# Decode attention steps in another order between the prompt's products of a decoder layer on eight cores

## Chip, cores and metric

The kernel runs on the 8 NeuronCores of one Trainium2 chip, the same program on each core with its own share of the data. The metric is the device time of one launch in microseconds (us), taken on the slowest core. Lower is better.

## What is computed

One decoder layer for a prompt of 1024 tokens and for 8 sequences of 8 new tokens that each have 4096 cached ones. The part that matters here is the mixer: one input projection gives queries, keys and values; the prompt attends to itself (three dilated groups, "B", and differential attention, "A"), and the new tokens attend to the paged cache:

```python
qa, ka, va, qb, kb, vb, ga, gb = project(rmsnorm(xs, mix_pre_norm[l]), w_in[l], pos_s)
k_past = cache_k[l, page_table].reshape(n_dec, past_len, A_HEADS, 2, HEAD_DIM)
v_past = cache_v[l, page_table].reshape(n_dec, past_len, A_HEADS, A_V)
oa = diff_finish(diff_attn_sample(qa, ka, va, k_past, v_past, lam), subln_w[l], lam_init, xs.dtype)
...
s_past = jnp.einsum('bqhce,bkhce->bchqk', q, k_past).astype(jnp.float32)
p = jax.nn.softmax(jnp.concatenate([s_past, s_new], axis=-1) * ATTN_SCALE, axis=-1)
a = p[:, 0] - lam * p[:, 1]
```

After it come the merge of the branches and a SwiGLU feed-forward block, which the change leaves alone.

## The kernel before

**Split of work.** Each core takes one block of 128 prompt tokens as its queries and one of the 8 decode sequences. It computes keys and values of all 1024 prompt tokens itself, section by section: sections 0 to 2 are the B groups, sections 3 to 6 pairs of A heads. Products with fp32 precision are made of three matmuls on a high and a low part of each operand. The weights of a chunk (keys or values of a section) are split into `p_whi` (ScalarE, L1019) and `p_wlo` (VectorE, L1208), in four slices, just when the last product of the chunk before them lets each slice go (`LAST_PRODUCTS`, `SPLITS_AT`).

**The list of steps.** `prompt_schedule` (L182) makes one list of steps, and every engine walks through the same list and does its part of each step, in order. So the place of a step in the list sets its place in every engine's queue. The steps, as (kind, number, piece):

- `k`, `v`: a product of the keys (six pieces in sections 3 to 6) or of the values (eight tiles) on TensorE, copied out by ScalarE (L1082, L1096); `rope_k`: the rotation of a k piece on VectorE (L1258 to L1263); `dec`, `sum`: the values of the new tokens; `turn_k`: the transposes of own keys.
- `score`, `exp`, `combine`, `turn_a`, `values`, `scale`: attention of one prompt unit (units 0 to 3 are B heads, 4 to 11 A heads): scores (L878, L886), mask and maximum on VectorE (L1357), exponential on ScalarE (L1129, L1134), transposes of the probabilities (L892, copied by ScalarE, L1121), product with the values (L901).
- `d_score g`, `d_turn g`, `d_values g`: the same for 256 cached tokens of the decode sequence, g from 0 to 15 (16 is for the new tokens). `d_score`: 16 matmuls (L918), reduction and running maximum on VectorE (L1402 to L1409), rescaling factor and exponential on ScalarE (L1144, L1148). `d_turn`: two transposes (L924), copied by VectorE (L1417). `d_values`: 16 matmuls (L937), copied by ScalarE (L1161), accumulated by VectorE (L1427, L1430).

**Shared buffers.** All products (`k`, `v`, `dec`, `sum`, `d_score`, `d_values` and so on) take turns in two PSUM tiles, `p_z0` and `p_z1`: product j may start when product j - 2 has been copied out. For a `d_score` that is when ScalarE's exponential has ended. All turns (`turn_k`, `turn_a`, `values`, `d_turn`) take turns in the same way in `p_t0` and `p_t1`. The pages of the cache lie in two buffers, filled in the order of the `d_score` and `d_values` steps (`duos`); GpSimd issues a load when the step two places before it in that order is done (L724).

**The order of the decode steps.** `past` lists them as score g, turn g - 1, values g - 1. `beside` spreads them evenly between the k and v products and the prompt's attention. `away_from_splits` then holds decode steps back while a split is under way: it is entered at a last product and left at the next `q`, `k`, `v` or `dec` that isn't a last one, and there all steps held back are put out together. Below, "head" is the start of a section's keys, "tail" the passage from its keys to its values.

Of the kernel before, what the change touches and what calls it, by code (L numbers as in the profile page):

```python
# [171 lines left out]
def last_of(chunk):  # L172

    kind, s = chunk
    return ("k", s, 2 * len(pieces_of(s)) - 1) if kind == KEY else ("v", s, len(tiles_of(s)) - 1)


LAST_PRODUCTS = [last_of(c) for c in SPLIT_ORDER[1:]]
# [3 lines left out]
def prompt_schedule():  # L182
# [27 lines left out]
    def past(first, last):  # L210

        steps = []
        for g in range(first, last):
            steps.append(("d_score", g, 0))
            if g > 0:
                steps += [("d_turn", g - 1, 0), ("d_values", g - 1, 0)]
        return steps

    def beside(one, other):
# [27 lines left out]
    def away_from_splits(steps):  # L247


        out, late, splitting = [], [], False  # L250
        for step in steps:
            if step[0] in ("q", "k", "v", "dec", "sum"):
                out.append(step)
                if step[0] != "sum":
                    splitting = step in LAST_PRODUCTS
                    if not splitting:
                        out, late = out + late, []
            elif splitting and step[0] in ("d_score", "d_turn", "d_values"):
                late.append(step)
            else:  # L260
                out.append(step)
        return out + late

    def scaled_in_time(steps):
# [18 lines left out]
    def squares(first, last):  # L283
        return [("square", k, 0) for k in range(first, last)]
    steps = [("first", 0, 0), ("q", 0, 0)] + squares(3, 4) + [("q", 0, 1)] + squares(4, 5)
    steps += [("k", 1, 0)] + squares(5, 6) + [("k", 1, 1)] + squares(6, 8) + [("q", 1, 0), ("q", 1, 1), ("mean", 0, 0)]
    steps += [("k", 2, 0), ("k", 2, 1), ("table", 0, 0)]
    steps += rotations(0) + [("index", 0, 0), ("rope_q", 0, 0)] + rotations(1) + [("rope_q", 1, 0)] + rotations(2)
    steps += queries(2) + values(0) + queries(3) + values(1) + queries(4) + values(2) + queries(5) + queries(6)
    steps += away_from_splits(beside(beside(keys(NG) + values(NG), attend(range(BH))), past(0, 5)))  # L290
    spread = (5, 9, 13, D_STEPS + 1)
    for pair in range(AH // 2):
        units = [BH + 2 * pair, BH + 2 * pair + 1]
        if pair < AH // 2 - 1:
            section = NG + pair + 1
            steps += away_from_splits(beside(beside(keys(section) + values(section), attend(units)),
                                             past(*spread[pair:pair + 2])))
        else:
            steps += finish(*units)
# [1640 lines left out]
```

## Time and profile before

| what | value |
|---|---|
| time, median of 3 runs (lowest, highest) | 661.47 us (657.9, 676.9) |
| profiled execution, device time | 656.59 us |
| its span on the slowest core, core 7 | 654.8 us |
| spans of the 8 cores | 642.5 to 654.8 us |
| mean granted TensorE clock of core 7 | 0.970 |
| VectorE, ScalarE and GpSimd busy on core 7 | 268.6, 197.2 and 76.6 us |
| HBM traffic over the span | 195 GB/s |

The span runs from the first to the last instruction of a core. The profile has one record for each instruction; idle time ahead of one is put down to what released it, as far as semaphore events show it, and is called "issue" where they show nothing. A matmul's end is modelled, so neighbouring rows of TensorE overlap a little (by 0.07 to 0.25 us). Some matmul records are missing.

### The profile page before, as it was taken

The page shows a single profiled execution, that of the slowest core. Times are in us where ns is not written, and L with a number is a line of the kernel's source. Part 1 is how long each engine was busy: PE and PEld are TensorE (multiplying, and loading weights), DVE is VectorE, ACT ScalarE, POOL GpSimd, SP SyncE. Part 2 cuts the span into 40 slices and gives each one's busy share as a digit, 9 for nine tenths or more (in the row PEclk, how much of TensorE's full clock was granted, in tenths as well). Part 3 has the DMA queues.
Part 4 walks back from the last instruction along what each step waited for, and adds up shares of the span by engine and source line. Part 5 has one row for each costly group of instructions (what it writes and reads, how often), then busy time and mean ns, then how long its engine had stood idle before and what let it go on. Part 6 is the DMA issues. An engine that isn't in the chain of part 4 may idle for free. (4 is left out here: it accounts for less than half of the span.)

```text
span 654.8 us, 11682 instructions; the slowest of 8 cores (642.5 to 654.8 us)
## 1 busy us (share of the span) xinstructions
PE 598.5 (91%) x4762; PEld 539.6 (82%) x4762; DVE 268.6 (41%) x666; ACT 197.2 (30%) x432; POOL 76.6 (12%) x106
## 2 busy tenths in 40 slices
PE   3969998889889999899989998989998799999995
PEld 2969987877769888797879787977888699999995
DVE  2654694353621277226550557033524432222002
ACT  3654332232432332423341424314332210001110
POOL 2300020021121242312221122000000000000000
PEclk9987998989999999899999999989998899999998
DMA  7853343763247466964562333049965568888980
GB/s 199 228 198 130 129 137 139 229 221 99 65 130 226 142 203 190 251 199 178 186 230 81 128 129 129 19 137 324 275 224 183 218 204 286 289 285 284 290 295 34
DMA packets 35477, 123.18 MB, mean 188 GB/s; under 512 B 6576, under 2 KB 10192, under 8 KB 32432
## 3 DMA queue, kind: packets, MB, share of 16 engines
q1 hardware_dynamic: 25664, 83.27, 38.6%
q0 software_dynamic: 9760, 39.16, 19.6%
q8 instruction: 38, 0.62, 0.4%
q14 instruction: 15, 0.12, 0.1%
HBM read 119.91 MB, written 7.96 MB: 195 GB/s over the span
## 5 line engine op out<-in xcount | busy, mean ns | idle before, releaser
L842 PE MATMUL p_z<-p_whi,h_hi 128*128 128x256 f32 x336 | 98.6, 293 | 1.1 <-DVE p_wlo L1208 1.0
L842 PE MATMUL p_z<-p_wlo,h_hi 128*128 128x256 f32 x336 | 95.0, 283 | 0.0
L842 PE MATMUL p_z<-p_whi,h_lo 128*128 128x256 f32 x336 | 94.9, 282 | 0.0
L1644 PE MATMUL m_b<-m_h,ring 128*128 128x136 f32 x704 | 84.6, 284 | 3.9 <-DVE m_h L1759 3.9
L1644 PEld LDWEIGHTS m_b<-m_h,ring 128*128 128x128 f32 x704 | 84.1, 194 | 4.3 <-issue 4.0
L829 PE MATMUL p_z<-h_hi,p_whi 128*128 128x344 f32 (+1 forms) x224 | 75.4, 336 | 9.4 <-ACT p_qT L1072 5.0
L829 PE MATMUL p_z<-h_hi,p_wlo 128*128 128x344 f32 (+1 forms) x224 | 72.9, 325 | 0.0
L829 PE MATMUL p_z<-h_lo,p_whi 128*128 128x344 f32 (+1 forms) x224 | 72.9, 325 | 0.0
L842 PEld LDWEIGHTS p_z<-p_whi,h_hi 128*128 128x128 f32 x336 | 64.0, 191 | 8.4 <-issue 3.3
L842 PEld LDWEIGHTS p_z<-p_whi,h_lo 128*128 128x128 f32 x336 | 64.1, 191 | 0.0
L842 PEld LDWEIGHTS p_z<-p_wlo,h_hi 128*128 128x128 f32 x336 | 64.0, 191 | 0.0
L829 PEld LDWEIGHTS p_z<-h_hi,p_whi 128*128 128x128 f32 x224 | 44.7, 200 | 14.4 <-issue 8.8
L724 POOL DMA_INDIRECT p_pages<-cache_v,p_rows x32 | 30.3, 946 | 183.3 <-PE p_z L937 120.2
L1208 DVE TENSOR_TENSOR p_wlo<-p_raw,p_whi 128x512 fp32r<-128x512 f32 x56 | 36.5, 687 | 35.1 <-ACT p_whi L1019 34.8
L1096 ACT ACTIVATE p_val<-p_z,p_rstd 128x256 f32<-128x256 f32 x42 | 19.8, 471 | 89.3 <-PE p_z L842 85.1
L724 POOL DMA_INDIRECT p_pages<-cache_k,p_rows x32 | 31.5, 984 | 120.8 <-PE p_z L918 65.1
L829 PEld LDWEIGHTS p_z<-h_hi,p_wlo 128*128 128x128 f32 x224 | 44.7, 200 | 0.0
L829 PEld LDWEIGHTS p_z<-h_lo,p_whi 128*128 128x128 f32 x224 | 44.6, 199 | 0.0
L1019 ACT ACTIVATE p_whi<-p_raw 128x512 fp32r<-128x512 f32 x56 | 34.1, 627 | 29.1 <-DMA p_raw<-w_sections 17.2
L1657 PE MATMUL m_b<-m_hid,ring 128*128 128x136 f32 x352 | 40.9, 279 | 0.0
L1657 PEld LDWEIGHTS m_b<-m_hid,ring 128*128 128x128 f32 x352 | 40.8, 190 | 0.0
L1357 DVE CUSTOM_DVE_ANT_0 p_prob<-p_scores,p_mask 128x1024 f32<-128x1024 f32 (+1 forms) x20 | 24.9, 1275 | 25.9 <-PE p_scores L886 16.8
(250 smaller groups left out, 846.6 us busy)
## 6 DMA issues: line engine op xcount, KB each, us to landing
ring<-w_own SPq DMA_DIRECT2D x94, 512.0 KB, 5.1
p_raw<-w_sections SPq DMA_DIRECT2D x20, 1024.0 KB
old_win_sample<-state_win POOLq DMA_DIRECT2D x8, 512.0 KB
p_pages<-xT SPq DMA_DIRECT2D x4, 516.0 KB, 13.3
b_kT<-win_kT SPq DMA_DIRECT2D x1, 1664.0 KB, 16.0
p_kT<-xT SPq DMA_DIRECT2D x2, 516.0 KB, 8.1
p_prob<-xT SPq DMA_DIRECT2D x2, 516.0 KB, 12.9
p_raw<-win_v SPq DMA_DIRECT2D x1, 1024.0 KB, 18.2
```

What stands on the lines that cost most here:

```text
L724: pool.indirect_dma_start(pages[l % RING_A][:, j, :], None, src[:, :], bass.IndirectOffsetOnAxis(rows[:, g:g + 1], 0)).then_inc(s_page[l % ...
L829: mm = nc.tensor.matmul(z[:, 0:cols.stop - cols.start], a[:, k, half * P:(half + 1) * P], b[:, k, cols], start=(k == 0 and part_ == 0), st ...
L842: mm = nc.tensor.matmul(z[:, 0:CW], a[:, k, tok], b[:, k, :], start=(k == 0 and part_ == 0), stop=(k == KT - 1 and part_ == 2))
L1019: nc.scalar.activation(w_hi[:, ks, :], w_raw[l % 2][:, ks, :], ACT.Copy).then_inc(s_whi, 1)
L1096: nc.scalar.activation(val[buf][:, at, :], z[:, 0:CW], ACT.Copy, scale=rstd[:, t:t + 1]).then_inc(s_evac, 1)
L1208: nc.vector.tensor_tensor(w_lo[:, ks, :], w_raw[l % 2][:, ks, :], w_hi[:, ks, :].bitcast(F32), ALU.subtract).then_inc(s_wlo, 1)
L1357: nc.vector.tensor_tensor_reduce(prob[:, cols], banks[:, cols], mask[:, 0:w], 1.0, NEG, ALU.add, ALU.max, s[:, MAX + c:MAX + c + 1]).then_ ...
L1644: mm = nc.tensor.matmul(out, w[:, k * P:(k + 1) * P], h2[:, k, :], start=(k == 0), stop=(k == KT - 1))
L1657: mm = nc.tensor.matmul(out, w[:, k * P:(k + 1) * P], hid[:, f, :], start=(f == 0), stop=(f == FB - 1))
```

## The change

It does two things in `prompt_schedule`. In `past`, the turn of g - 1 now stands ahead of score g and no longer behind it; values g - 1 stays behind score g. In `away_from_splits`, a step held back is no longer put out with all others at the first product after the split: one is put out behind each `k`, `v`, `rope_k`, `turn_a` or `values` step, and while any is held back, further decode steps queue up behind it, so that their own order stays.

```diff
@@ -211,9 +211,11 @@
 
         steps = []
         for g in range(first, last):
+            if g > 0:
+                steps.append(("d_turn", g - 1, 0))
             steps.append(("d_score", g, 0))
             if g > 0:
-                steps += [("d_turn", g - 1, 0), ("d_values", g - 1, 0)]
+                steps.append(("d_values", g - 1, 0))
         return steps
 
     def beside(one, other):
@@ -249,16 +251,15 @@
 
         out, late, splitting = [], [], False
         for step in steps:
-            if step[0] in ("q", "k", "v", "dec", "sum"):
-                out.append(step)
-                if step[0] != "sum":
-                    splitting = step in LAST_PRODUCTS
-                    if not splitting:
-                        out, late = out + late, []
-            elif splitting and step[0] in ("d_score", "d_turn", "d_values"):
+            decode = step[0] in ("d_score", "d_turn", "d_values")
+            if step[0] in ("q", "k", "v", "dec"):
+                splitting = step in LAST_PRODUCTS
+            if decode and (splitting or late):
                 late.append(step)
             else:
                 out.append(step)
+            if late and not splitting and step[0] in ("k", "v", "rope_k", "turn_a", "values"):
+                out.append(late.pop(0))
         return out + late
 
     def scaled_in_time(steps):
```

The change moves instructions on every engine. Line numbers of the changed kernel are one higher from there on. Three places follow.

VectorE at the head of section 5, before. Row one closes decode score 9; the four ISA rows and the one behind them are the mask and maximum of prompt unit 6, the next four the rotation of k piece 0, the last row the copy of decode turn 8:

```order
L1409 TENSOR_SCALAR p_dst<-p_dmax 128x1
L1357 ISA p_prob,p_st0<-p_scores,p_mask 128x1024
L1357 ISA p_st0 128x1
L1357 ISA p_prob,p_st0<-p_scores,p_mask 128x1024
L1357 ISA p_st0 128x1
L1360 TENSOR_SCALAR p_st0<-p_st0 128x2
L1258 STREAM_SHUFFLE p_swapped<-p_kT0 128x344
L1260 TENSOR_TENSOR p_swapped<-p_swapped,p_tab 128x344
L1261 TENSOR_TENSOR p_kT0<-p_kT0,p_tab 128x344
L1263 TENSOR_TENSOR p_kT0<-p_kT0,p_swapped 128x344
L1417 COPY p_dkeep<-p_t0 128x256
```

The same place of the changed kernel:

```order
L1418 COPY p_dkeep<-p_t0 128x256
L1358 ISA p_prob,p_st0<-p_scores,p_mask 128x1024
L1358 ISA p_st0 128x1
L1358 ISA p_prob,p_st0<-p_scores,p_mask 128x1024
L1358 ISA p_st0 128x1
L1361 TENSOR_SCALAR p_st0<-p_st0 128x2
L1259 STREAM_SHUFFLE p_swapped<-p_kT0 128x344
L1261 TENSOR_TENSOR p_swapped<-p_swapped,p_tab 128x344
L1262 TENSOR_TENSOR p_kT0<-p_kT0,p_tab 128x344
L1264 TENSOR_TENSOR p_kT0<-p_kT0,p_swapped 128x344
L1403 TENSOR_REDUCE p_dst<-p_z0 128x1
L1407 TENSOR_TENSOR p_dmax<-p_dmax,p_dst 128x1
```

The copy of turn 8 has moved ahead of the prompt's score, and the reduction of decode score 9 behind the score and the rotation.

ScalarE at the tail of section 5, before. The first row is the split of the values' weights, then come the copies of the last k piece and of `dec`, the two operations of decode score 11, the exponentials of prompt unit 7, and the copies of v piece 0 (`p_val0`), of `sum` and of decode values 10 (`p_dval`):

```order
L1019 ACTIVATE p_whi<-p_raw0 128x512 x4
L1082 ACTIVATE p_kT0<-p_z0 128x344
L1102 ACTIVATE p_decpart<-p_z1 128x256
L1144 ACTIVATE p_dst<-p_dmax,p_dst 128x1
L1148 ACTIVATE p_dprob1,p_dst<-p_z0,p_dst 128x256
L1134 ACTIVATE p_prob,p_st1<-p_prob,p_st1 128x1024 x2
L1096 ACTIVATE p_val0<-p_z1,p_rstd 128x256
L1107 ACTIVATE vnA<-p_z0,p_rstd 8x256
L1161 ACTIVATE p_dval<-p_z1 128x256
```

The same place of the changed kernel, up to the copies of turn_k (`p_kown`, `p_kdec`):

```order
L1020 ACTIVATE p_whi<-p_raw0 128x512 x4
L1083 ACTIVATE p_kT0<-p_z0 128x344
L1103 ACTIVATE p_decpart<-p_z1 128x256
L1135 ACTIVATE p_prob,p_st1<-p_prob,p_st1 128x1024 x2
L1097 ACTIVATE p_val0<-p_z0,p_rstd 128x256
L1108 ACTIVATE vnA<-p_z1,p_rstd 8x256
L1097 ACTIVATE p_val0<-p_z0,p_rstd 128x256
L1145 ACTIVATE p_dst<-p_dmax,p_dst 128x1
L1149 ACTIVATE p_dprob1,p_dst<-p_z1,p_dst 128x256
L1114 ACTIVATE p_kown<-p_t0 128x256
L1115 ACTIVATE p_kdec<-p_t0 8x256
```

The two operations of decode score 11 have moved behind the copies of v pieces 0 and 1.

TensorE in section 3, behind k piece 1, before: the turns of prompt unit 0 (L892) with decode turn 0 (L924) among them:

```order
L829 MATMUL p_z1<-h_lo,p_whi 128x344
L892 MATMUL p_t1<-ident,p_prob 128x128 x4
L892 MATMUL p_t0<-ident,p_prob 128x128 x4
L924 MATMUL p_t1<-ident,p_dprob0 128x128 x2
L892 MATMUL p_t0<-ident,p_prob 128x128 x2
L829 MATMUL p_z0<-h_hi,p_whi 128x344
```

The same place of the changed kernel:

```order
L893 MATMUL p_t0<-ident,p_prob 128x128 x4
L893 MATMUL p_t1<-ident,p_prob 128x128 x4
L919 MATMUL p_z1<-p_pages1,qsA 32x256 x8
L893 MATMUL p_t0<-ident,p_prob 128x128 x2
L830 MATMUL p_z0<-h_hi,p_whi 128x344
```

Decode turn 0 is gone from there (it now stands ahead of k piece 1), and decode score 1 stands in its place.

## Rows read from the trace of the kernel before

**Rows 1.** The page: busy time by engine; granted clock in 40 slices.
```profile
PE 598.5 (91%) x4762; PEld 539.6 (82%) x4762; DVE 268.6 (41%) x666; ACT 197.2 (30%) x432; POOL 76.6 (12%) x106
...
PEclk9987998989999999899999999989998899999998
```

**Rows 2.** Waits of TensorE, 133 to 433 us: total, times, longest.
```profile
PE p_z L937 <- ACT p_val L1096: 5.2, 3, 1.7
PE p_z L829 <- DVE p_wlo L1208: 4.5, 1, 4.5
PE p_t L892 <- ACT p_aT L1121: 3.2, 2, 2.7
PE p_z L937 <- issue: 2.9, 3, 1.0
PE p_t L892 <- DVE p_dkeep L1417: 1.2, 1, 1.2
PE p_t L924 <- ACT p_aT L1121: 0.9, 1, 0.9
```

**Rows 3.** Timeline of TensorE, head of section 5: start, length, idle before.
```profile
297.66 1.07 PE L918 MATMUL p_z<-p_pages,qsA 128*32 128x256 f32 x16
298.66 1.99 PE L886 MATMUL p_scores<-p_kT,p_qT 64*128 64x512 f32 x8
...
305.73 1.07 PE L937 MATMUL p_z<-p_pages,p_dkeep 128*32 128x256 f32 x16 [0.95 <-issue]
```

**Rows 4.** Timeline of VectorE at the same head.
```profile
298.80 0.42 DVE L1402 TENSOR_REDUCE p_dst<-p_z 128x1 f32<-128x256 f32 x1 [3.38 <-PE p_z L918]
...
299.45 0.15 DVE L1409 TENSOR_SCALAR p_dst<-p_dmax 128x1 f32<-128x1 f32 x1
300.69 1.23 DVE L1357 CUSTOM_DVE_ANT_0 p_prob<-p_scores,p_mask 128x1024 f32<-128x1024 f32 x1 [1.09 <-PE p_scores L886]
...
303.21 0.55 DVE L1258 STREAM_SHUFFLE p_swapped<-p_kT 128x344 f32<-128x344 f32 x1
...
305.21 0.42 DVE L1417 COPY p_dkeep<-p_t 128x256 f32<-128x256 f32 x1
```

**Rows 5.** Timeline of TensorE, tail of section 5.
```profile
330.10 1.05 PE L918 MATMUL p_z<-p_pages,qsA 128*32 128x256 f32 x16
...
336.62 1.07 PE L937 MATMUL p_z<-p_pages,p_dkeep 128*32 128x256 f32 x16 [1.74 <-ACT p_val L1096]
...
340.58 0.27 PE L866 MATMUL p_t<-ident,p_kT 128*128 128x128 f32 x1
```

**Rows 6.** Timeline of ScalarE at the same tail.
```profile
333.19 0.29 ACT L1144 ACTIVATE p_dst<-p_dmax,p_dst 128x1 f32<-128x1 f32 x1 [2.46 <-DVE p_dst L1409]
...
336.11 0.46 ACT L1096 ACTIVATE p_val<-p_z,p_rstd 128x256 f32<-128x256 f32 x1
...
341.22 0.38 ACT L1113 ACTIVATE p_kown<-p_t 128x256 f32<-128x256 f32 x1
...
341.76 0.57 ACT L1121 ACTIVATE p_aT<-p_t 128x512 f32<-128x512 f32 x1
```

**Rows 7.** Timeline of TensorE in section 3, last turn_a of unit 1.
```profile
171.33 0.44 PE L892 MATMUL p_t<-ident,p_prob 128*128 128x128 f32 x2 [1.21 <-DVE p_dkeep L1417]
```

**Rows 8.** Timeline of ScalarE at the head of section 5, end of decode score 9.
```profile
300.19 0.19 ACT L1148 ACTIVATION_READ_ACCUMULATOR p_dprob<-p_z,p_dst 128x1 f32 x1
```

**Rows 9.** Timeline of VectorE at the tail, first row behind the split.
```profile
330.04 0.54 DVE L1258 STREAM_SHUFFLE p_swapped<-p_kT 128x344 f32<-128x344 f32 x1
```

**Rows 10.** Last page load: timeline of GpSimd; window (last two: DMA share, GB/s).
```profile
400.99 0.94 POOL L724 DMA_INDIRECT p_pages<-cache_v,p_rows  x1 [5.47 <-PE p_z L918]
...
406.00:407.00 1.00, 0.83 (x16) 0.41 (x16) 0.96 (x2) 0.58 (x2) 0.00 (x0) 1.00 0.31 127
```

**Rows 11.** Windows; third number from the right is the clock. Core 7, then core 0.
```profile
267.00:270.00 3.00, 3.00 (x16) 3.00 (x15) 0.61 (x2) 0.09 (x1) 2.40 (x3) 0.50 1.51 337
...
168.00:171.00 3.00, 3.00 (x13) 3.00 (x12) 0.30 (x1) 1.01 (x2) 0.00 (x0) 0.50 0.00 0
```

## Prediction

> **What bounds the kernel now.** I read the page first: TensorE is busy for 598.5 of 654.8 us, 91% of the span, and no other engine passes 41% [rows 1]. So the time is TensorE's own work plus its waits, and a change that only reorders can win no more than the waits in the part that it touches. That part runs from about 133 us (first k product of section 3) to about 433 us (last v product). The view of waits for this stretch is therefore the one that matters [rows 2]: on the slowest core TensorE waits 5.2 us in 3 places for the copy of a v product, 2.9 us in 3 places for something that the profile calls "issue", 3.2 + 1.2 + 0.9 us around the transposes of the probabilities, and 4.5 us at its start for a weight split. The last lies ahead of every moved step and stays. Each other wait falls in one of three places.
>
> *Heads.* At the start of the keys of sections 4, 5 and 6 the decode values step waits 0.95 us. In section 5 it is ready at 304.78 and starts at 305.73 [rows 3]. What it waits for is VectorE's copy of the turned probabilities, which ends at 305.21 + 0.42 = 305.63 [rows 4]. On VectorE that copy stands behind the score pass of the prompt unit (from 300.69) and behind the rotation of a k piece (from 303.21).
>
> *Tails.* At the change from keys to values of the same sections the decode values step waits 1.74 us [rows 5]. It needs the copy of v piece 0, which ScalarE starts only at 336.11, since the exponential of decode score 11 (from 333.19) and the two of the prompt unit stand ahead of it [rows 6]; that decode exponential is itself late because VectorE was busy.
>
> *Section 3.* There are waits of 0.88, 0.47, 1.21 and 2.73 us. The first three hang on d_turn standing between the transposes turn_a in the two PSUM tiles that all turns share: the third is the 1.21 us that turn_a waits for VectorE's copy of d_turn 1 [rows 7]; the first is the 0.88 us that d_turn 0 waits for a copy on ScalarE [rows 2].
>
> **The change, part by part.** Nothing is added or removed: the same steps, instructions and DMAs are issued, so the sum holds waits only. Everything else is priced at nothing because TensorE's own rows are the same.
>
> *Section 3.* Once d_turn leads its score, no d_turn stands between two turn_a of units 0 and 1, and the three waits go: 0.88 + 0.47 + 1.21 = 2.56 us [rows 2, 7]. Two small ones come. turn_a of unit 0 now comes about 0.2 us before VectorE has finished "combine". And v piece 1 uses the PSUM tile of decode score 3, which now stands only about 1.2 us ahead (a sum and two transposes); the score needs 0.80 us of VectorE (298.80 to 299.60) and 0.78 of ScalarE (to 300.38) before the tile is free [rows 4, 8], so some 0.5 us. Net -1.9 us. The 2.73 us wait I leave as it is: only four of the eight cores have it, and nothing in their rows tells me its source.
>
> *Heads, three times.* d_turn 8 and its copy now go ahead of the score pass, so that wait ends. But decode score 9 moves behind the prompt's score, and values step 8 uses the same PSUM tile (it is two products later), so it waits for score 9's exponential. Worked out for section 5: the prompt score starts about 0.7 us earlier and ends near 299.95 (298.66 + 1.99 less 0.7 [rows 3]). VectorE then runs the score pass, 2.5 us (300.69 to 303.2), the rotation, 2.0 (303.21 to 305.21), and the reduction of score 9, 0.80 [rows 4]: 305.25. ScalarE adds 0.78 [rows 8]: 306.05, and 0.1 us later values starts. TensorE is ready at 304.78 as before. The wait becomes 1.4 us in place of 0.95: +0.4 each.
>
> *Tails, three times.* After the last k piece, decode score 11 and d_turn 10 no longer stand ahead of v piece 0. They were cover for the weight split, so I looked at what is left: values, dec, 2.9 us in all. VectorE ends the split by 330.04, where its next work begins [rows 9], and TensorE comes to v piece 0 where decode score 11 starts now, at 330.10 [rows 5]. The cover is just enough; if it fell short, each slice of the split would cost its length, about 0.7 us. ScalarE has no decode exponential ahead of the prompt's, so the v copy follows the product at once and the 1.74 us go. Late next is turn 11: its PSUM tile is free when ScalarE has copied turn_k, which stands behind the exponential of score 11. TensorE from 330.10, with 3.1 us for a v piece (values 10 ends at 337.69, turn_k starts behind v 1 at 340.58 [rows 5]) and 0.4 to 0.6 for a turn or a sum: v 0 to 333.3, turn 10 and sum to 334.2, v 1 to 337.25, score 11 to 338.3, turn_k, turn_a and values 10 to 340.2. VectorE and ScalarE: 338.35 + 0.80 + 0.78 = 339.93, then the two turn_k copies, 0.54 us (341.22 to 341.76) [rows 6]: 340.5. So 0.35 us. Net -1.4 each.
>
> *Page loads.* POOL issues the pages of a step when the step two places before it in the same queue is done. From the end of score 11 to score 12 there lie now turn_k, turn_a, values 10, turn 11 and its wait, two v pieces and a turn_a, by the durations above 9.1 us; before, turn 10, v 0, sum, values 10 with its wait, v 1, turn_k and turn_a lay there, about 10.4. The last page load is issued from 400.99, and its traffic dies out between 406 and 407 [rows 10]: about 6 us after the decode score that released it. It stays hidden by 3 us.
>
> *The clock.* The granted clock reads 0.50 from 267 to 270 us, right behind the 1.74 us wait that ended at 265.57; on core 0 it reads 0.50 from 168 to 171, behind the waits of 0.47 and 1.21 us [rows 11]. 0.50 is 1.2 GHz, 1.00 is 2.4. Read core by core, five cores drop so behind one of the 1.74 us waits (5 of 24) and three behind the pair in section 3; none of the 24 waits of 0.95 us is followed by a drop. On core 7 the price is 3 x 0.50 = 1.5 us. With the wait gone I take the drop as gone: -1.5 us. The Trainium skill says of this (TensorE: Matmul & The Clock Gate, "What's actually happening") that the throttled state is the default and that recent activity of TensorE releases it. By that rule the shorter waits also return clock; without it the sum would stop at the waits. The rule also speaks against the change, since the head's wait grows.
>
> **Sum.** -1.9 (section 3) + 3 x (0.4 - 1.4) (heads and tails) = -4.9; with the clock -6.4 us. The profiled execution took 656.6 us (span 654.8 and 1.8 around it), which becomes 650.2. The median of the runs shown is 661.5, 4.9 above it; against that median I forecast 655.
>
> **Rivals.**
> A. *The new waits give most of it back.* The head's wait of 1.4 us lies between one that never drops the clock (0.95) and one that did in 5 of 24 cases (1.74). If it does as often as the tails did, the 1.5 us are not won; if it does at two heads of the slowest core, 3 us more are lost: -4.9 + 3 = -1.9, so 657 to 660. For it: the wait is certain if my VectorE order holds. Against it: TensorE is fully busy for 4 us ahead of it, while the tails' wait follows small steps.
> B. *More is won.* If ScalarE and VectorE have gaps enough that no new wait arises, all 2.56 + 3 x (0.95 + 1.74) = 10.6 us and the 1.5 of the clock go, 649; with the 2.73 us wait of section 3 too, 646. Against it: the head's chain is in plain rows.
> C. *Slower: pages come late for scores 8 and 12* (16 needs none). Place: the v pieces of sections 4 and 5, where the distance has shrunk to 9.1 us. It decides when a load lands later than that; to pass +2% (13 us) it must cost 18 us over two places, a landing 18 us after its release, against about 6 seen. Now two loads follow within 2 us, so some stretching is real, but not so much. Time: above 675.
> D. *Nothing changes*, because TensorE's waits only move to the next engine in line: 661. My working of the tails speaks against it: there ScalarE has time to spare once the decode exponential is out of its way.
>
> **Numbers.** Forecast (3.5 to 9 us won) 0.60; A 0.18; B 0.10; D 0.09; C 0.03. The range goes from B without the last wait to D: 649 to 662. A measurement of this kernel tells about 2% from no change, which is 13 us. Only the far end of B passes that on the fast side, 0.06; only C on the other, 0.03; within 2%: 0.91.
>
> **What would show it.** Right: in the tails the decode values step starts with no wait for the v copy, and a wait under 0.5 us stands at the next turn; in the heads it waits about 1.4 us, for ScalarE's d_prob and not for VectorE's copy; turn_a of units 0 and 1 don't wait; the spans fall by 5 to 6 us on all cores, and the waits between 133 and 433 us from 17.9 to about 13 us. Wrong: waits at a decode score for a DMA (C), clock below 1.00 behind the heads (A), or v piece 0 waiting for the split.

## The result and the profile after

The changed kernel took 651.13 us, median of 4 runs (649.55 to 670.27); the kernel before, in the same comparison, 659.68 us, median of 4 (657.85 to 676.9). The ratio is 0.990, 95% interval 0.986 to 0.993. Ratios leave out executions that were disturbed by a lower clock on one die, medians do not, so ratios carry the verdicts here. The forecast was 655 us, 649 to 662, "within 2%"; both the median and the ratio lie inside it. The profiled execution took 651.39 us (span 649.6, on core 2) where that of before took 656.6 (span 654.8, on core 7).

The page of the changed kernel, its busy time and its granted clock by slices, beside [rows 1]:

```profile
PE 600.6 (92%) x4762; PEld 539.9 (83%) x4762; DVE 268.4 (41%) x666; ACT 196.8 (30%) x432; POOL 77.8 (12%) x106
...
PEclk9887998979999999999999999989998899999998
```

TensorE is the bound as before, and its busy time did not fall (600.6 us on this core, 598.5 on the slowest of before). The gain is idle time. The waits of TensorE on the slowest core, from 131 to 423 us (us in total, times, longest), to be read against [rows 2]:

```profile
PE p_z L830 <- DVE p_wlo L1209: 3.8, 1, 3.8
PE p_z L938 <- ACT p_dprob L1149: 3.7, 3, 1.2
PE p_z L843 <- ACT p_dprob L1149: 1.0, 1, 1.0
PE p_t L925 <- ACT p_kdec L1115: 0.6, 3, 0.2
PE p_z L938 <- ACT p_val L1097: 0.5, 1, 0.5
PE p_t L893 <- DVE p_st L1369: 0.4, 1, 0.4
PE p_z L843 <- ACT p_val L1097: 0.3, 1, 0.3
```

The 5.2 us for a v product's copy and the waits around the transposes are gone. The decode values step at the heads now waits for `p_dprob`, 1.2 us each. The five rows behind it are new small waits, 2.8 us in all.

The slowest core differs between the two profiled runs, so I added up TensorE's rows on every core, from the start of decode score 0 to the end of the last v product ("the stretch"; the wait for the weight split lies ahead of it). Means over the eight cores:

| us | before | forecast | after |
|---|---|---|---|
| section 3, turns and v piece 1 | 2.56 | 0.7 | 1.12 |
| section 3, turn_a wait of up to 2.73 on cores 4 to 7 | 1.15 | 1.15 | 0 |
| three heads | 2.86 | 4.2 | 3.72 |
| three tails | 5.22 | 1.05 | 0.63 |
| a v piece in section 6 | 0 | 0 | 0.32 |
| values 2 and score 8, nearly all page loads | 0 | 0 | 0.81 |
| all waits | 11.79 | 7.1 | 6.60 |
| stretch | 291.9 | | 286.4 |

The stretch shrank by 5.6 us, of which 5.2 are waits. On the slowest cores it went from 293.3 to 286.25 us, 7.05 less, but the decode steps of core 2 started 1.1 us later than those of core 7 had (140.1 against 139.0), and what follows took 0.7 us longer: 5.2 in all, as the spans say. Core by core the stretch fell by 3.2 to 7.9 us. The spans hide that, since the cores start their decode steps at 131.7 to 141.1 us in one run and at 133.5 to 140.1 in the other: they moved by anything from -11.7 to +4.9 us, -4.5 in the mean.

**Heads.** Head of section 5 on core 2, VectorE, then ScalarE, then TensorE (start, length, idle before); before, this was [rows 3, 4]:

```profile
299.25 0.52 DVE L1264 TENSOR_TENSOR p_kT<-p_kT,p_swapped 128x344 f32<-128x344 f32 x1
299.69 0.42 DVE L1403 TENSOR_REDUCE p_dst<-p_z 128x1 f32<-128x256 f32 x1
```

```profile
300.72 0.46 ACT L1149 ACTIVATE p_dprob<-p_z,p_dst 128x256 f32<-128x256 f32 x1
```

```profile
301.32 1.07 PE L938 MATMUL p_z<-p_pages,p_dkeep 128*32 128x256 f32 x16 [1.24 <-ACT p_dprob L1149]
```

The chain is the one forecast: the rotation, then the reduction of decode score 9, then its exponential, then values 8. The wait is 1.24 us in all 24 places (within 0.01 us).

**Tails.** Tail of section 5 on core 2, TensorE and ScalarE, beside [rows 5, 6]:

```profile
332.59 1.07 PE L919 MATMUL p_z<-p_pages,qsA 128*32 128x256 f32 x16
...
334.62 1.07 PE L938 MATMUL p_z<-p_pages,p_dkeep 128*32 128x256 f32 x16
335.90 0.44 PE L925 MATMUL p_t<-ident,p_dprob 128*128 128x128 f32 x2 [0.21 <-ACT p_kdec L1115]
```

```profile
328.36 0.19 ACT L1135 ACTIVATION_READ_ACCUMULATOR p_prob<-p_prob,p_st 128x1 f32 x1
328.92 0.47 ACT L1097 ACTIVATE p_val<-p_z,p_rstd 128x256 f32<-128x256 f32 x1 [0.36 <-PE p_z L843]
```

ScalarE now waits for the v product, no longer the other way round, and the values step starts at once. The late one is the next turn, 0.21 us.

**Page loads.** What was not forecast: on core 7 decode score 8 waits for its pages. TensorE from the step that frees the page buffer, and GpSimd's issues:

```profile
259.08 1.07 PE L919 MATMUL p_z<-p_pages,qsA 128*32 128x256 f32 x16
...
270.40 0.85 PE L919 MATMUL p_z<-p_pages,qsA 128*32 128x256 f32 x12 [1.49 <-DMA p_pages<-cache_k,p_rows]
```

```profile
260.46 0.96 POOL L725 DMA_INDIRECT p_pages<-cache_k,p_rows  x1 [11.84 <-PE p_z L919]
261.69 0.94 POOL L725 DMA_INDIRECT p_pages<-cache_k,p_rows  x1 [0.27 <-issue]
262.64 0.55 POOL L732 DMA_DIRECT2D old_win_sample<-state_win  x1
263.46 1.11 POOL L725 DMA_INDIRECT p_pages<-cache_v,p_rows  x1 [0.27 <-issue]
```

Score 7 ends at 260.15 and score 8 is ready at 270.40 - 1.49 = 268.91, so the load has 8.8 us. It was there 10.2 us after the release. In the same queue, right behind it, goes one of the copies of the sliding windows' state, 512 KB. Values step 2 shows the same on core 7: 6.6 us from its release, the pages there after 7.6, a wait of 0.94.

**Clock.** In the kernel before, 9 drops to 0.50 lay in the stretch over the eight cores (2, 1, 1, 1, 0, 1, 2, 1 by core) [rows 11]. In the changed kernel there is none on any core. If the waits are subtracted from the stretch, TensorE's own work before was 278.5 us on the core without a drop, 279.9 to 280.0 on the five with one, 281.45 on the two with two: a drop costs 1.45 us. After, with none, it is 279.7 to 279.8 on every core. So the order itself costs 1.2 us of TensorE's time, and the mean account is -5.2 (waits) - 1.6 (nine drops over eight cores) + 1.2 = -5.6.

Three of the nine drops lie behind the pair of waits of 0.47 and 1.21 us in section 3, five behind a tail, and one, on core 6, behind the turn_a wait, 2.27 us there. Behind the stretch nothing has changed: the first product of the next stage waits some 2 us on some cores, and two of eight cores drop behind it in either run.

Part of the 1.2 us stands in the rows of what follows a decode turn. Core 3 at the tail of section 4, before and after:

```profile
252.68 0.44 PE L924 MATMUL p_t<-ident,p_dprob 128*128 128x128 f32 x2
252.87 0.36 PE L842 MATMUL p_z<-p_whi,h_hi 128*128 128x256 f32 x1
```

```profile
252.94 0.38 PE L925 MATMUL p_t<-ident,p_dprob 128*128 128x128 f32 x2
253.25 0.60 PE L860 MATMUL p_z<-p_decpart,p_decsum 128*8 128x256 f32 x2
```

From the start of the turn to the start of what follows it is 0.19 us where that is a product of the prompt, 0.31 where it is a sum or a score. Seven turns per core have such a follower now, one had before. Summed over all kinds of neighbours by their median distance, such changeovers account for about 0.7 us, an estimate; the other 0.5 I could not assign.

### The profile page after: what moved, and what is told of

Read it like the earlier page. It is cut to its first block and busy times, and to the rows that moved or that the text cites. A ratio compares the mean times of both kernels' runs of the same rounds, so it can differ in the third digit from the quotient of the medians.

```text
span 649.6 us, 11682 instructions; the slowest of 8 cores (639.5 to 649.6 us)
## 1 busy us (share of the span) xinstructions
PE 600.6 (92%) x4762; PEld 539.9 (83%) x4762; DVE 268.4 (41%) x666; ACT 196.8 (30%) x432; POOL 77.8 (12%) x106
## 5 line engine op out<-in xcount | busy, mean ns | idle before, releaser
L725 POOL DMA_INDIRECT p_pages<-cache_v,p_rows x32 | 31.6, 988 | 134.8 <-PE p_z L919 68.1
## 6 DMA issues: line engine op xcount, KB each, us to landing
b_kT<-win_kT SPq DMA_DIRECT2D x1, 1664.0 KB, 15.4
p_prob<-xT SPq DMA_DIRECT2D x2, 516.0 KB, 12.8
```

Source lines behind the costliest of these rows:

```text
L725: pool.indirect_dma_start(pages[l % RING_A][:, j, :], None, src[:, :], bass.IndirectOffsetOnAxis(rows[:, g:g + 1], 0)).then_inc(s_page[l % ...
```

## The experiments

All kernels compute the whole reference; only the order of steps differs. The stretch and the waits in it are means over the eight cores of one profiled run, as above; the three runs of the whole change differ by 0.6 us in it. Each ratio is taken against the kernel before on the same chip, and chips differ: the kernel before has a median of 672.58 us on the chip on which the two halves of the change first ran and 656.02 on that of the last comparison. No ratio here lies beyond 2% by its whole interval.

| kernel | ratio (95%) | stretch | waits |
|---|---|---|---|
| before | 1 | 291.9 | 11.8 |
| the whole change, again | 0.992 (0.986 to 0.998) | 285.9 | 6.2 |
| the whole change, a third time | 0.993 (0.990 to 0.996) | 286.5 | 6.7 |
| turns ahead alone | 0.988 (0.985 to 0.992) | 286.0 | 6.0 |
| turns ahead alone, again | 0.991 (0.988 to 0.994) | 285.7 | 5.9 |
| release one by one alone | none | 295.0 | 12.8 |
| release all at once | 0.996 (0.993 to 0.999) | 290.8 | 10.9 |
| exponential first | 0.999 (0.991 to 1.007) | 288.2 | 7.7 |
| exponential last | 0.999 (0.991 to 1.007) | 290.7 | 10.9 |
| scores ahead too | 0.982 (0.979 to 0.985) | 284.8 | 4.5 |
| turns and scores ahead | 0.988 (0.980 to 0.996) | 283.4 | 3.6 |
| turns and scores ahead, again | 0.990 (0.987 to 0.993) | 283.4 | 3.6 |
| copies later | none | 287.3 | 7.2 |

### The two halves of the change

**Turns ahead alone** is only the edit in `past`; the rule for held steps is the old one.

```diff
+            if g > 0:
+                steps.append(("d_turn", g - 1, 0))
             steps.append(("d_score", g, 0))
             if g > 0:
-                steps += [("d_turn", g - 1, 0), ("d_values", g - 1, 0)]
+                steps.append(("d_values", g - 1, 0))
```

> The first part of the change alone: the turn of g - 1 stands ahead of score g, and steps held back by a split are still put out all at once behind dec. My theory: this part wins only in section 3, where turn_a no longer waits for d_turn (2.56 us of waits go, 0.36 and about 0.5 come); in the heads it costs 0.3 us each (1.24 in place of 0.95, for score g's exponential); in the tails the 1.74 us wait of the decode values step for the v copy stays, three times, and with it drops of the granted clock to about 0.5 behind some of these waits on most cores. Sum against the kernel before: about -1 us, ratio 0.998. Rival: the order of turn and score is what wins, also in the tails; then the tails' wait is gone here and the ratio is near that of the whole change, 0.990.

Measured: 664.22 us against 672.58, ratio 0.988 (0.985 to 0.992). The expectation missed badly: this half gives all that the whole change gives. The waits of core 0, from 135 to 425 us:

```profile
PE p_z L939 <- ACT p_dprob L1150: 3.7, 3, 1.2
PE p_t L926 <- ACT p_kdec L1116: 0.9, 3, 0.3
PE p_z L844 <- ACT p_dprob L1150: 0.5, 1, 0.5
PE p_t L894 <- DVE p_st L1370: 0.3, 1, 0.3
PE p_z L844 <- ACT p_val L1098: 0.3, 1, 0.3
```

The 1.74 us waits of the tails are absent, although decode score and turn stand ahead of v piece 0 as before. ScalarE at the tail of section 4, core 3, tells why:

```profile
250.45 1.14 ACT L1136 ACTIVATE p_prob<-p_prob,p_st 128x1024 f32<-128x1024 f32 x1
...
251.59 1.14 ACT L1136 ACTIVATE p_prob<-p_prob,p_st 128x1024 f32<-128x1024 f32 x1
...
253.55 0.46 ACT L1150 ACTIVATE p_dprob<-p_z,p_dst 128x256 f32<-128x256 f32 x1
...
254.71 0.47 ACT L1098 ACTIVATE p_val<-p_z,p_rstd 128x256 f32<-128x256 f32 x1 [0.61 <-PE p_z L844]
```

The prompt's exponentials now run ahead of the decode one. In the schedule the step `exp` of the prompt stood between the decode score and the decode turn; when these two change places, `exp` ends up ahead of the score. In the kernel before, the decode exponential stood first and waited for VectorE's late reduction, with everything else behind it [rows 6].

**Release one by one alone** is only the edit in `away_from_splits`, with the turns behind the scores.

> The second part alone: the turn stays behind its score's successor, steps held back are released one at a time. My theory: the tails' 1.74 us wait for the v copy goes, but without the turn ahead the score comes first and v piece 1 stands right behind a sum, so it waits about 1 us for that score's exponential, a net of -0.7 per tail; section 3 keeps 0.88, 0.47 and 1.21, heads keep 0.95. With a tail wait near 1 us the clock drops become rarer. Sum: -2 to -3.5 us, ratio about 0.996. Rival: the release alone carries the whole gain (-6 us, 0.990), and the turn's place doesn't matter.

Measured: two runs of about 674 us (profiled: 674.45), too few for a ratio, beside a median of 672.58 for the kernel before. The expectation, 2 to 3.5 us won, missed: it is not faster, and its stretch is 3.1 us longer, 1.0 of it waits and 2.1 TensorE's own work, with nine clock drops in both. What the 2.1 us are I could not assign. The first waits of core 7:

```profile
PE p_z L841 <- ACT p_dprob L1147: 3.8, 3, 1.3
PE p_z L936 <- issue: 2.9, 3, 1.0
PE p_z L917 <- DMA p_pages<-cache_k,p_rows: 2.6, 2, 2.0
PE p_z L936 <- DMA p_pages<-cache_v,p_rows: 1.2, 1, 1.2
PE p_t L891 <- DVE p_dkeep L1416: 1.2, 1, 1.2
```

The tails' wait has moved to v piece 1 (1.3 us, for the decode exponential), as expected, and three waits of section 3 stay. Not expected was that pages come late for values 2 and for scores 8 and 12, 2.9 us in the mean over the cores.

**Release all at once** is the whole change, but with all held steps put out together behind v piece 0.

```diff
             if late and not splitting and step[0] in ("k", "v", "rope_k", "turn_a", "values"):
-                out.append(late.pop(0))
+                out, late = out + late, []
```

> The whole change, but the steps held back are put out together at the first k, v, rope, turn_a or values step behind the split, so turn 10, score 11 stand behind v 0 and values 10 behind the sum. It tells what one at a time is worth against merely holding them back until the v product. My theory: values 10 then waits for score 11's exponential, about 1.2 us in each tail in place of 0.21 at the next turn; against the changed kernel +3 us, ratio to before 0.994. Rival: only the place of the release behind v 0 matters; then no wait above 0.3 us in the tails and 0.990.

Measured: 0.996 (0.993 to 0.999), near what was expected. At the tails the values step waits for the decode exponential, which the v piece alone did not give time for (core 7, section 4):

```profile
257.01 1.07 PE L938 MATMUL p_z<-p_pages,p_dkeep 128*32 128x256 f32 x16 [1.29 <-ACT p_dprob L1149]
```

So a release one at a time is needed only because the new rule holds back the score and turn in the first place.

### Is it ScalarE's order?

Two kernels exchange only the decode score and the step `exp` at the three tails. **Exponential first** is the kernel before with `exp` ahead of the score; **exponential last** is turns ahead alone with `exp` behind it. The step `exp` has work for ScalarE only, so no other engine's order changes. The edit of the first is below; the second looks for the same pair the other way round.

```diff
+        for i in range(2, len(out)):
+            if (out[i - 1][0], out[i][0]) == ("d_score", "exp") and "dec" in (out[i - 2][0], out[i - 3][0]):
+                out[i - 1], out[i] = out[i], out[i - 1]
```

> The kernel before with one exchange at each of the three tails: the prompt's exponential is issued ahead of the decode score instead of behind it, which changes only ScalarE's order; the turns stand behind the scores as before. Theory: the 1.74 us wait is an order of ScalarE, where the decode exponential waits for VectorE's late reduction and the prompt's two exponentials and the v copy wait behind it. Then the wait falls to 0.1 to 0.3 us, and no clock drop follows in the tails: -4.7 us of waits, about -5.5 with the clock, 0.992. The 0.88, 0.47, 1.21 and 0.95 us waits stay. Rival: the wait comes from where the decode score and turn stand on TensorE; then 1.74 us stay and the ratio is 1.00.

> Turns ahead alone, with the opposite exchange at the three tails: the decode score ahead of the prompt's exponential, as in the kernel before. By the same theory the wait at the decode values step returns, at 1.9 to 2.1 us (the reduction comes 0.3 us later behind the end of dec than in the kernel before, since the copy of the turn stands ahead of it), 3 times, some of them with a clock drop behind: +5.5 to +7 us on the turns ahead, ratio 0.997. Rival: having the turn ahead of the score is itself what ends the wait; then it stays at 0.2 us and the ratio is 0.988.

Exponential last: the wait is back at 1.70 to 1.78 us (forecast 1.9 to 2.1) in all 24 places, ratio 0.999. Core 3, ScalarE, then TensorE:

```profile
257.51 0.45 ACT L1158 ACTIVATE p_dprob<-p_z,p_dst 128x256 f32<-128x256 f32 x1
...
259.09 1.13 ACT L1144 ACTIVATE p_prob<-p_prob,p_st 128x1024 f32<-128x1024 f32 x1
...
260.22 0.46 ACT L1106 ACTIVATE p_val<-p_z,p_rstd 128x256 f32<-128x256 f32 x1
```

```profile
260.73 1.07 PE L947 MATMUL p_z<-p_pages,p_dkeep 128*32 128x256 f32 x16 [1.71 <-ACT p_val L1106]
```

Exponential first: the waits of the tails fall to between 0 and 0.44 us. Both waits thus follow the order of two operations on ScalarE, wherever the turn stands. The ratio is nevertheless 0.999 (0.991 to 1.007) and not 0.992. Its slowest core, 2:

```profile
PE p_z L926 <- DMA p_pages<-cache_k,p_rows: 3.0, 1, 3.0
PE p_z L945 <- issue: 2.9, 3, 1.0
PE p_t L900 <- DVE p_dkeep L1425: 1.2, 1, 1.2
```

With the tail 1.7 us shorter, score 8 comes 8.8 us behind the end of score 7, where it had 10.4 before (11.9 on the two cores with a clock drop in between), and waits 0.3 to 3.05 us for its pages on six of the eight cores. Also ten clock drops lie in its stretch, where before had nine. Core 5, behind the waits of 0.47 and 1.21 us in section 3 (third number from the right is the clock):

```profile
171.00:174.00 3.00, 3.00 (x13) 3.00 (x12) 0.69 (x1) 1.19 (x2) 0.00 (x0) 0.50 0.00 0
```

All eight cores drop there in this run; three did in [rows 11]'s run, and six in that of release one by one, with the same waits. The other two drops lie behind page waits of 1.85 and 3.05 us. The stretch is still 3.7 us shorter in the mean, which the interval cannot show. So it is the waits that tie the tails to ScalarE's order; that this kernel's whole time gains by it is not shown.

### The heads

**Scores ahead too** is the whole change, and at the heads the decode score g goes right behind turn g - 1, ahead of the prompt's score, as it stood before. **Turns and scores ahead** is the same function on top of turns ahead alone.

```diff
+            turned = ("d_turn", step[1] - 1, 0)
+            if step[0] == "d_score" and turned in out:
+                at = out.index(turned) + 1
+                if any(s[0] == "score" for s in out[at:]):
+                    out.insert(at, step)
+                    continue
```

> The whole change, and in the three heads decode score g moves right behind decode turn g - 1, ahead of the prompt's score. My theory of the heads: the 1.24 us wait is VectorE's queue (score pass and rotation ahead of the reduction of decode score g); with the reduction ahead of the pass the wait goes to 0 in all three heads and nothing else waits, so -3.7 us against the changed kernel: ratio to before about 0.984. Rival: the wait moves on, since the prompt's score, its exponential and turn_a now come 1 us later: then turn_a of that unit waits about 1 us behind k 2, and the ratio stays at 0.989.

> Turns ahead alone (old rule for steps held back by a split), and at the heads of sections 4, 5 and 6 the decode score too ahead of the prompt's score. The three head waits of 1.24 us should go as they did with the whole change, and 0.47 us at k piece 2 come in their place: -2.3 us. There should be no wait for a page load, since scores 8 and 12 and values step 2 keep their old distances: stretch 283.7 us, waits 3.5 us, ratio 0.984. Rival: page loads have nothing to do with distance; then values step 2 waits 0.2 to 1.3 us on some cores here as well.

Measured: 0.982 (0.979 to 0.985) and 0.988 (0.980 to 0.996). The three waits of 1.24 us go in both, and three of 0.47 us at a k piece come, which the first of the two expectations did not have. Turns and scores ahead, core 7, from 135 to 425 us; its first row, 2.1 us at a product behind the stretch, is left out:

```profile
PE p_z L844 <- ACT p_kT L1097: 1.4, 3, 0.5
PE p_t L939 <- ACT p_kdec L1129: 0.9, 3, 0.3
PE p_z L952 <- ACT p_val L1111: 0.6, 3, 0.2
PE p_z L857 <- ACT p_dprob L1163: 0.5, 1, 0.5
PE p_t L907 <- DVE p_st L1383: 0.4, 1, 0.4
PE p_z L857 <- ACT p_val L1111: 0.3, 1, 0.3
```

There is no wait for a page load on any core. The heads' wait of the change is thus the price of moving the score behind the prompt's score, and some two thirds of it can be avoided. The 0.982 does not make scores ahead too the better of the two: it was run on one chip only, its stretch is the longer one (284.8 against 283.4 us), and it does wait for pages (0.2 to 1.75 us, at values 2 or score 8).

### The page loads

**Copies later** is the whole change, with the copies of the sliding windows' state starting 8 page loads later (`SHIFT_AFTER` 18 in place of 10), behind the load for score 9.

> The changed kernel, with the copies of the sliding windows' state (512 KB each, issued between page loads by the same queue) starting 8 page loads later, behind the load for decode score 9 instead of at score 5. Theory: score 8 waits 0.2 to 1.5 us on most cores for pages because only 8.8 us lie between the end of score 7, which releases its page buffer, and its own start, and because its load, which takes 10 us there against 6 at the end of the stretch, shares the queues with these copies. Then score 8 waits on no core here, and score 12, as close to its release and now beside the copies, waits some 0.2 to 1.5 us instead. Rival: the load is slow there for another reason (weights, or the second page load right behind it); then the wait at score 8 stays.

Measured in one run: score 8 waits on two cores (0.98 and 1.02 us), where it waited on four to six in the three runs of the whole change. Score 12, which now has a copy behind its load, waits 1.25 us on one core, where it waited on none of 24. Both lean towards the copies making a load slower, but it is no clean answer. Values step 2, whose load stands ahead of all copies in either kernel, waits for its pages on six cores here and on three or four in the runs of the whole change, so counts move by as much with no cause that was touched; and without the copies score 8's load is still late on two cores.

What is clean is the distance from the end of score 7 to the point at which score 8 could start:

| distance, us | kernels | cores on which score 8 waits for pages |
|---|---|---|
| 7.2 | release one by one | 7 of 8 |
| 8.8 | the whole change, three runs | 14 of 24 |
| 8.8 | exponential first; scores ahead too; copies later | 6, 3 and 2 of 8 |
| 10.4 to 11.9 | before | 0 of 8 |
| 13.5 | release all at once | 0 of 8 |
| 15.4 to 17.1 | turns ahead alone and turns and scores ahead, two runs each; exponential last | 0 of 40 |

At score 12 the whole change has the same 8.7 us and never waits (24 places), while release one by one, with 7.2, waits on seven of eight cores, 0.17 to 1.93 us. So the load lands sooner there than at score 8.

### One chip for three orders

> The changed kernel once more, on the same chip as the kernel with the turns ahead alone (which took 0.988 of before). Theory now: the second half of the change, holding steps back and releasing them one at a time, is worth nothing beside the first half, since the stretch from the first decode score to the last v product took 286.4 us on average over the cores here and 286.0 there: ratio 0.988 to 0.990. Rival (my prediction's account of the tails): the release is what takes the 1.74 us waits away, so the whole change must beat its first half by some 3 us: 0.984.

> Turns ahead alone and the decode scores ahead of the prompt's at the heads, once more: 3.6 us of waits in the stretch where the kernel before has 11.8 and turns ahead alone 6.0. Ratio to before 0.983, and 2.5 us under turns ahead alone in the same call. Rival: TensorE's own changeovers eat it, as they did part of the gain of the change; then it is 1 us or less under it.

> Turns ahead alone, once more, now on the same chip as the whole change: 0.988, within 1 us of the whole change. Rival (the release of held steps has a worth of its own): 3 us behind the whole change.

> The whole change once more, beside the two others on one chip: 0.989, within 1 us of turns ahead alone, and slightly behind it if anything, since only the whole change waits for page loads (0.2 to 1.5 us at values step 2 and score 8). Rival: 3 us ahead of turns ahead alone.

The first repeat of the whole change came to lie on another chip than turns ahead alone, so it could not be compared with it: 0.992 (0.986 to 0.998). Side by side on one chip: the kernel before 656.02 us, the whole change 650.45, turns ahead alone 647.96, turns and scores ahead 647.63. Their ratios are 0.993 (0.990 to 0.996), 0.991 (0.988 to 0.994) and 0.990 (0.987 to 0.993). The rule for held steps has no worth of its own beside the turns ahead; if anything it costs a little, since of these two only the kernel with it waits for pages. The last gain was expected larger: per core it is there, stretch 283.4 against 285.7 and mean span of the eight cores 639.3 against 641.3 us in the profiled runs, but the slowest core of a run is the one that started late or lost time behind the stretch (core 0 here, which starts its decode steps at 138.65 us where the mean is 134.7), and the medians differ by 0.3 us. Turns and scores ahead, and scores ahead too, have the shortest stretches; both are at least as fast as the two kernels of this case.

## Why the prediction was right, and where it was not

**The bound and the places** held: heads, tails and section 3 are where the time came from, and rival D (nothing moves) fell with the tails.

**Section 3, -1.9 us.** The three waits went, 2.56 us. The two small ones came larger: turn_a 0.36 in place of 0.2, v piece 1 0.5 us on four cores and 1.0 to 1.1 on the others in place of 0.5. Two things were missed. Leaving the 2.73 us wait "as it is" was wrong: at turn_a it is gone, 1.15 us in the mean over the cores and all 2.73 on what was the slowest core. Behind the second half microsecond at v piece 1 on four cores lies a shorter pause of VectorE at the same page loads (last section). And values step 2 had lost its distance to the step that frees its pages, from 8.7 us on cores 0 to 3 (11.5 on core 7, the long wait included) to 6.6 to 7.3, which costs 0.45 us in the mean.

**Heads, +0.4 us each.** The mechanism held link by link; the size was +0.29 (1.24 in place of 0.95, where 1.4 was forecast).

**Tails, -1.4 us each.** 1.74 went and 0.21 came: -1.53. The cover for the weight split was enough, as worked out. The stated reason, that ScalarE has no decode exponential ahead of the prompt's, is what exponential first and last confirm. But the prediction read it as the work of holding the score and turn back. The exchange of turn and score does it alone; my expectation for that half then repeated the error. The order of the steps on TensorE was read closely; where the step `exp`, whose work is ScalarE's, stood between them was not.

**Page loads, "hidden by 3 us".** This step failed. The distance was worked out well, 9.1 us against 8.7 measured at score 12 and 8.8 at score 8. The landing was taken as 6 us from the last load, at 401 us [rows 10]. At score 12 the load was indeed always there in time; at score 8 it took 10.2 us on core 7. That is rival C at small size: up to 1.5 us, not 18.

**"Everything else is priced at nothing because TensorE's own rows are the same."** This step failed too: the same rows with new neighbours cost TensorE 1.2 us, 0.7 of it at changeovers.

**Clock, -1.5 us.** A drop costs 1.45 us and none is left in the stretch. Rival A's drops behind the heads did not come: none follows any of the 72 waits of 1.24 us in the three traces of the whole change. The nine drops of before were one run's draw, though: the waits of section 3 alone brought three, six or eight in three runs, so the 1.5 us are a forecast that another run of the kernel before could have missed. The Trainium skill (TensorE: Matmul & The Clock Gate, "What's actually happening") has the full clock as something that TensorE's recent activity releases; the trace agrees in that every drop to 0.50 in the stretch lies behind a wait, but not every wait is followed by one.

**The sum.** Waits fell by 5.2 us in the mean over cores where 4.7 were forecast (the table's -1.86, +1.34 and -4.17; the prediction's terms, rounded, gave 4.9), helped by the wait not counted on and hurt by the pages. With the clock the profiled time should have been 650.2 and was 651.4 us. In the mean over the cores the 1.2 us of TensorE's own work took back most of the clock's gain. Between the two slowest cores it went otherwise, and there luck had a part: the stretch fell by 7.05 us where 6.4 were forecast, with a wait of 2.73 us gone that was to stay, and 1.8 us came back ahead of the stretch and behind it, where no step was moved. Two signs that were named in advance did not show: the spans fell on six of eight cores and not on all, and the waits between 133 and 433 us went from 17.9 on core 7 to 10.3 on core 2, not to about 13. The forecast of 655 added the 4.9 us by which the median of the runs shown lay above the profiled run, and that gap did not return: the median after is 651.13, 0.3 us below its profiled run. Without it the forecast would have been 650, 1 us too low; with it, it came out 3.9 us too high.

## What to carry to other kernels

When a planner exchanges two steps, look at what other steps stand between them and on which engine: here the gain came from a ScalarE step that changed its place beside them, and a far simpler edit than the one made gives it. A wait on a prefetched buffer is read from the distance between the step that frees the buffer and the step that needs it; shortening a stall elsewhere shortens that distance, and the landing time must be taken from a load with the same traffic beside it. And count TensorE's changeovers when narrow steps get new neighbours: here they came to 0.7 us, half a clock drop.

## What the hardware showed that I had not expected

**Clock drops.** The same wait does not always bring one. The pair of 0.47 and 1.21 us was followed by a clock drop on three of eight cores in one run, on six in another (release one by one) and on all eight in a third (exponential first); waits of 1.70 to 1.78 us in 6 of 48 places (before, and exponential last); waits of 0.95 us in none of 72 places and waits of 1.24 us in none of 192, over all traces. On one chip the clock also read 0.82 from 251 to 255 us and 0.83 from 288 to 292 us on core 6 of turns ahead alone, in the middle of TensorE's work and behind no wait.

**Page loads.** A load of the same size took about 6 us at one place and 10 at another.

**A pause of VectorE.** The wait of 1.9 to 2.7 us on cores 4 to 7 in section 3, in which ScalarE and VectorE both stood still, is there in the kernel before and in exponential first, whose order is the same up to that point. A shorter one stands at the same page loads in the whole change. VectorE's reduction of decode score 3, core 2, then core 7:

```profile
185.98 0.42 DVE L1403 TENSOR_REDUCE p_dst<-p_z 128x1 f32<-128x256 f32 x1 [0.95 <-PE p_z L860]
180.79 0.43 DVE L1403 TENSOR_REDUCE p_dst<-p_z 128x1 f32<-128x256 f32 x1 [0.44 <-PE p_z L919]
```

The product that it reads ends at 185.41 on core 2 and at 180.72 on core 7, so it starts 0.57 us late on the one and 0.07 on the other. In every trace in which it is late, it is so on the four cores of one die and on no other: 0.5 to 0.9 us as a rule, 1.75 to 1.92 on four cores of three other orders. In all these traces GpSimd issues the four parts of two page loads in one row, 1.2 us apart. In the five traces with turns ahead and the old rule for held steps 3.4 us lie between the second issue and the third, and no core pauses. That is where to look; the cause stays open.
